# A transposed inverse by turning, and a last stage written out tile by tile

### What does this kernel compute?

```python
lhs = a_mat + jnp.eye(CHUNK, dtype=f32)          # unit lower triangular, per head and chunk
sol = lax.linalg.triangular_solve(lhs, rhs, left_side=True, lower=True, unit_diagonal=True)
...
x = x + merged @ w_out[l]                        # x2 of the kernel
h2 = rms_norm(x, norm_ffn[l])
x = x + hierarchical_moe(h2, ...)                # per token: gate0 * y0 + gate1 * y1
return rms_norm(x, norm_final)
```

### Which lines change?

In delta, `outer` forms only Y'M for X in levels 1 to 5. Y is then the transpose of the whole new X: four transposes on TensorE (`turn_x`), placed behind the next level's `middle`, and an unmasked copy by VectorE. Level 6 forms M'Y as before. The gate products are dealt out anew, still 72 a chunk, and some ScalarE and TensorE steps change places. x2 (8.4 MB) is read into SBUF during the experts, two tiles after each four experts' weights. The last stage is written out for its 16 tiles without loops: no x2 loads, no copies of gates and destinations, and the final scaling of odd tiles goes to ScalarE and GpSimd.

```diff
                 pe.wait_ge(e["m_copied"], n * ND + l)
                 pe.wait_ge(e["y_step"], n * NY + l)
+                if l < ND:
+                    each(pe, p0, Y[:, p, :, :], M).then_inc(e["x_mm"], 1)
+                else:
+                    each(pe, p1, M, Y[:, p, :, :]).then_inc(e["y_mm"], 1)
+
+            def turn_x(n, l):
+
+                pe.wait_ge(e["y_step"], n * NY + l)
                 if l == 1:
                     pe.wait_ge(e["pt_done"], n + 1)
-                if l < ND:
-                    each(pe, p0, Y[:, p, :, :], M).then_inc(e["x_mm"], 1)
-                each(pe, p1, M, Y[:, p, :, :]).then_inc(e["y_mm"], 1)
+                turn(pe, p1, X).then_inc(e["x_turned"], 1)
 
...
                 gram(n)
-                stream.products(pe, 8)
+                stream.products(pe, 6)
                 if t >= 0:
                     new_values(t)
                 turn_a(n)
-                stream.products(pe, 8)
+                stream.products(pe, 6)
                 turn_v(n)
                 if t >= 0:
                     use_values(t)
-                stream.products(pe, 8)
+                stream.products(pe, 6)
                 for l in range(1, LEVELS):
                     middle(n, l)
-                    stream.products(pe, 6)
+                    if l > 1:
+                        turn_x(n, l - 1)
+                    stream.products(pe, 5)
                     outer(n, l)
-                    stream.products(pe, 2)
-                    if l == 4 and t >= 0:
+                    stream.products(pe, 4)
+                    if l == 5 and t >= 0:
                         turn_o(t, n)
...
             def copy_m(n, l):
                 act.wait_ge(e["m_done"], n * ND + l)
-                if n * ND + l > 1:
-                    act.wait_ge(e["y_mm"], n * ND + l - 1)
+                if l > 1:
+                    act.wait_ge(e["x_mm"], n * (ND - 1) + l - 1)
+                elif n:
+                    act.wait_ge(e["y_mm"], n)
                 act.activation(M[:, :, :], p2[:, :, :], ACT.Copy).then_inc(e["m_copied"], 1)
...
                 key_part(n)
                 if t >= 0:
                     copy_values(t)
-                stream.copy(act, GROUPS * r)
                 copy_m(n, 1)
                 if t >= 0:
                     square(t)
+                stream.copy(act, GROUPS * r)
                 copy_m(n, 2)
                 if t >= 0:
                     deviation(t)
                 copy_m(n, 3)
+                copy_m(n, 4)
                 stream.copy(act, GROUPS * r + 1)
-                copy_m(n, 4)
                 copy_m(n, 5)
...
                     dve.wait_ge(e["x_mm"], n * (ND - 1) + l)
                     dve.wait_ge(e["x_step"], n * NX + l)
                     dve.copy_predicated(X[:, :, :], mask(c.below, l), p0[:, :, :]).then_inc(e["x_step"], 1)
-                dve.wait_ge(e["y_mm"], n * ND + l)
-                dve.wait_ge(e["y_step"], n * NY + l)
-                dve.copy_predicated(Y[:, n % 2, :, :], mask(c.above, l), p1[:, :, :]).then_inc(e["y_step"], 1)
+                    dve.wait_ge(e["x_turned"], n * (ND - 1) + l)
+                    dve.wait_ge(e["y_step"], n * NY + l)
+                    dve.tensor_copy(Y[:, n % 2, :, :], p1[:, :, :]).then_inc(e["y_step"], 1)
+                else:
+                    dve.wait_ge(e["y_mm"], n + 1)
+                    dve.wait_ge(e["y_step"], n * NY + l)
+                    dve.copy_predicated(Y[:, n % 2, :, :], mask(c.above, l), p1[:, :, :]).then_inc(e["y_step"], 1)
...
+                for s in range(TILES):
+                    t = i * TILES + s
+                    sp.dma_start(x2_all[:, bass.ds(t, 1), :], x2_dram[bass.ds(t, 1)].rearrange("a p d -> p a d")).then_inc(x2_in, 16)
+            sp.wait_ge(x2_in, NT * 16)
...
+            for t in range(NT):
+                sp.wait_ge(e["odd_ready"] if t % 2 else e["even_ready"], t // 2 + 1)
+                sp.dma_start(out[t], res[:, t % B, :]).then_inc(stored[t % B], 16)
             for p in range(B):
...
+                sp.wait_ge(stored[p], NT // B * 16)
         @block.gpsimd
         def _(pool):
...
+            def last_product(t):
+                pool.wait_ge(e["scaled"], t // 2 + 1)
+                if t >= B:
+                    pool.wait_ge(stored[t % B], t // B * 16)
+                pool.tensor_tensor(res[:, t % B, :], scaled_row[:, :], nl[:, :], ALU.mult).then_inc(e["odd_ready"], 1)
+            for t in range(NT):
+                if t >= B:
+                    pool.wait_ge(e["summed"], t - B + 1)
+                for s in range(2):
+                    pool.indirect_dma_start(out=ys[:, t % B, s, :], out_offset=None, in_=y_rows,
+                                            in_offset=bass.IndirectOffsetOnAxis(ap=c.dest[:, t, s:s + 1], axis=0)).then_inc(y_in[t % B], 16)
+                if t == B - 1:
+                    pool.wait_ge(nl_in, 16)
+                done = t - B
+                if done > 0 and done % 2:
+                    last_product(done)
+            for t in range(NT - B, NT):
+                if t % 2:
+                    last_product(t)
         @block.scalar
         def _(act):
...
+            def scale(t):
+                act.wait_ge(e["rs_done"], t + 1)
+                if t > 1:
+                    act.wait_ge(e["odd_ready"], t // 2)
+                act.activation(scaled_row[:, :], sum_[:, t % B, :], ACT.Copy, scale=rs[:, t:t + 1]).then_inc(e["scaled"], 1)
+            for t in range(NT):
+                act.wait_ge(e["summed"], t + 1)
+                act.activation(junk[:, :], sum_[:, t % B, :], ACT.Square, accum_out=ss[:, t:t + 1]).then_inc(e["squared"], 1)
+                act.wait_ge(e["squared"], t + 1)
+                act.activation(sd[:, t:t + 1], ss[:, t:t + 1], ACT.Sqrt, scale=1.0 / D, bias=c.eps[:, 0:1]).then_inc(e["sd_done"], 1)
+                if t and (t - 1) % 2:
+                    scale(t - 1)
+            scale(NT - 1)
         @block.vector
         def _(dve):
...
+            def add(t):
+                dve.wait_ge(y_in[t % B], t // B * 32 + 32)
+                dve.scalar_tensor_tensor(out=one[:, t % 2, :], in0=ys[:, t % B, 0, :], scalar=c.gates[:, t, 0:1], in1=x2_all[:, t, :], op0=ALU.mult,
                                          op1=ALU.add).then_inc(e["half"], 1)
                 dve.wait_ge(e["half"], t + 1)
...
+                if t >= B:
+                    dve.wait_ge(e["squared"], t - B + 1)
+                    if t % 2:
+                        dve.wait_ge(e["scaled"], (t - B) // 2 + 1)
+                    else:
+                        dve.wait_ge(e["even_ready"], (t - B) // 2 + 1)
+                dve.scalar_tensor_tensor(out=sum_[:, t % B, :], in0=ys[:, t % B, 1, :], scalar=c.gates[:, t, 1:2], in1=one[:, t % 2, :], op0=ALU.mult,
                                          op1=ALU.add).then_inc(e["summed"], 1)
...
+            def finish(t):
+                dve.wait_ge(e["sd_done"], t + 1)
+                dve.reciprocal(rs[:, t:t + 1], sd[:, t:t + 1]).then_inc(e["rs_done"], 1)
+                if t % 2 == 0:
+                    dve.wait_ge(e["rs_done"], t + 1)
+                    if t >= B:
+                        dve.wait_ge(stored[t % B], t // B * 16)
+                    dve.scalar_tensor_tensor(out=res[:, t % B, :], in0=sum_[:, t % B, :], scalar=rs[:, t:t + 1], in1=nl[:, :], op0=ALU.mult,
+                                             op1=ALU.mult).then_inc(e["even_ready"], 1)
+            dve.wait_ge(nl_in, 16)
+            for t in range(NT):
+                add(t)
+                if t:
+                    finish(t - 1)
+            finish(NT - 1)
```

More of the change, by code:

```diff
@@ L985, in delta_rule @@
         ins, z_in, dn_in, o_out = ph.sems("ins", 2), ph.sem("z_in"), ph.sem("dn_in"), ph.sems("o_out", 2)
-        names = ("made", "q_read", "ks", "gram", "turned_k", "turned_v", "vn", "nA", "m_done", "x_mm", "y_mm", "o_acc", "pv", "o_turned",
+        names = ("made", "q_read", "ks", "gram", "turned_k", "turned_v", "vn", "nA", "m_done", "x_mm", "x_turned", "y_mm", "o_acc", "pv", "o_turned",
                  "expd", "kd", "vn_copied", "m_copied", "osq_done", "sd_done",
@@ L2056, in _, with experts @@
             do(dve.tensor_copy(c.place_token[:, :], places[:, 0:NB]))
-def experts(nc, c, h2_rows, w13, w2, y_dram):
+def experts(nc, c, h2_rows, w13, w2, y_dram, x2_dram, x2_all):
     KE = DE // P
+    TILES = NT * SLOTS // N_EXP
     with Phase(nc, "moe") as ph:
@@ L2076, in experts @@
         none, cleared, none_ready = ph.sb("none", [P, D]), ph.sem("cleared"), ph.sem("none_ready")
+        x2_in = ph.sem("x2_in")
         block = ph.block()
@@ L2313, in _, with combine @@
             copy_y(last * SLOTS + 3, 1)
-def combine(nc, c, x2_dram, y_rows, nl_row, out):
+def combine(nc, c, x2_all, y_rows, nl_row, out):
     B = 4
@@ L2321, in combine @@
         nl = ph.sb("nl", [P, D])
[L2322 to L2328, removed]
+        ys = ph.sb("ys", [P, B, 2, D])
```

(20 more changed lines are left out.)

### Where does the old version spend its time?

How to read it: one execution, slowest core, us unless ns; L and a number is a source line. 1 busy time by engine, 2 the same in 40 slices (tenths; PEclk the granted TensorE clock), 3 DMA queues, 4 the chain that set the end, 5 groups by cost and what they waited for, 6 DMA issues and landing times. The chain is left out here.

```text
span 3592.9 us, 43145 instructions
## 1 busy us (share of the span) xinstructions
PE 3255.4 (91%) x15900; PEld 2526.3 (70%) x15901; DVE 1397.0 (39%) x1944; ACT 1087.2 (30%) x1743; POOL 625.9 (17%) x488
## 2 busy tenths in 40 slices
PE   5899999999699999998999998999898599999970
PEld 4677888888589999987888887877787344444430
DVE  6544385486434444433233232344322411111117
ACT  4455211111133333323444443337332011111113
POOL 3110111111322221211101100044321110010004
PEclk8999999999899999998999999999999699999995
DMA  2212211221223333214122211543332456896439
GB/s 112 91 54 70 71 59 59 75 71 49 86 87 81 88 95 80 81 53 179 62 80 74 80 59 72 195 146 119 113 123 94 187 195 243 315 347 235 160 122 374
DMA packets 164060, 443.15 MB, mean 123 GB/s; under 512 B 13360, under 2 KB 70720, under 8 KB 147936
## 3 DMA queue, kind: packets, MB, share of 16 engines
q1 hardware_dynamic: 137760, 345.90, 28.5%
q0 software_dynamic: 16928, 61.52, 4.6%
q10 hardware_dynamic: 9216, 33.56, 2.3%
HBM read 310.12 MB, written 130.81 MB: 123 GB/s over the span
## 5 line engine op out<-in xcount | busy, mean ns | idle before, releaser
L145 PE MATMUL front_pp<-h_hi,front_w_hi 128*128 128x512 f32 (+1 forms) x1152 | 455.9, 396 | 24.9 <-POOL h_lo L483 24.9
L146 PE MATMUL front_pp<-h_lo,front_w_hi 128*128 128x512 f32 (+1 forms) x1152 | 451.6, 392 | 0.0
L147 PE MATMUL front_pp<-h_hi,front_w_lo 128*128 128x512 f32 (+1 forms) x1152 | 451.4, 392 | 0.0
L2159 PE MATMUL moe_pu<-moe_wa,moe_xT 128*128 x832 | 368.6, 596 | 4.6 <-issue 2.9
L583 DVE SCALAR_TENSOR_TENSOR front_work<-front_work,front_taps 128x2048 f32<-128x2048 f32 x120 | 312.5, 2604 | 4.3
L2159 PEld LDWEIGHTS moe_pu<-moe_wa,moe_xT 128*128 128x128 f32 x832 | 158.9, 191 | 205.2 <-issue 205.2
L145 PEld LDWEIGHTS front_pp<-h_hi,front_w_hi 128*128 128x128 f32 (+1 forms) x1152 | 217.2, 189 | 74.7 <-POOL h_lo L483 19.3
L146 PEld LDWEIGHTS front_pp<-h_lo,front_w_hi 128*128 128x128 f32 (+1 forms) x1152 | 217.4, 189 | 48.3 <-issue 1.9
L147 PEld LDWEIGHTS front_pp<-h_hi,front_w_lo 128*128 128x128 f32 (+1 forms) x1152 | 217.1, 188 | 47.2
L487 POOL TENSOR_TENSOR front_w_lo<-front_raw,front_w_hi 128x1024 fp32r<-128x1024 f32 x37 | 110.9, 2998 | 700.9 <-ACT front_w_hi L379 700.9
L2178 PE MATMUL moe_py<-moe_wb,moe_prodT 128*128 x416 | 194.8, 611 | 37.8 <-issue 22.8
(11 more groups left out here) (349 smaller groups left out, 6198.7 us busy)
## 6 DMA issues: line engine op xcount, KB each, us to landing
moe_wa<-in_w_dram SPq DMA_DIRECT2D x32, 2048.0 KB, 10.9
moe_wb<-in_w_dram SPq DMA_DIRECT2D x32, 1024.0 KB, 6.9
y_blocks<-moe_y ACTq DMA_DIRECT2D x52, 512.0 KB, 6.0
mix_gate<-wide SPq DMA_DIRECT2D x48, 512.0 KB, 3.9
wide<-front_work SPq DMA_DIRECT2D x20, 1024.0 KB, 6.5
front_raw<-in_w_blocks_dram SPq DMA_DIRECT2D x37, 512.0 KB, 4.3
kept<-front_work SPq DMA_DIRECT2D x12, 1024.0 KB, 6.4
delta_qkv<-kept SPq DMA_DIRECT2D x48, 256.0 KB, 11.6
```

The source lines that it names most:

```text
L145: eng.matmul(out, w_hi(k), x_hi(k), start=(k == 0), stop=False)
L146: eng.matmul(out, w_hi(k), x_lo(k), start=False, stop=False)
L147: last = eng.matmul(out, w_lo(k), x_hi(k), start=False, stop=(k == n - 1))
L2159: last = pe.matmul(pu[:, p, :], xT[:, p, k * P:(k + 1) * P], wa[:, bass.ds(slot, 1), k, :].rearrange("p a n -> p (a n)"), start=(k == 0), ...
```

### How fast was the old version?

| | |
|---|---|
| profiled execution | 3594.54 us, span 3592.9 us |
| busy share | PE 91%, PEld 70%, DVE 39%, ACT 30%, POOL 17% |
| mean granted TensorE clock | 0.957 |
| delta's levels, first and last instruction that touches Y | 938.4 and 1605.8 us |
| first DMA of the last stage | 3500.16 us |
| GpSimd subtraction, 128x1024 (L923) | 2386 ns mean |

### Faster or slower?

Faster: a run takes 1.1% less time than it did.

The changed kernel takes 3554.1 us, median of 4 runs (3552.1 to 3555.2), beside 3594.3 us: a ratio of 0.9886, 95% interval 0.9871 to 0.9902, or 40 us. The chance given to that was 0.91, the range was 3547 to 3582 us, and the forecast 3565 us.

A forecast was written before the change was run, and what follows sets the result against it. Delta was taken as bound by TensorE, the last stage after the change by GpSimd. 3593.7 - 19 (delta) - 11 (last stage) + 1 gave about 3565 us, range 3547 to 3582.

The forecast's parts named there:

- TensorE's time: Delta, 80 levels: exchanging a 0.89 us product for 0.44 us of transposes saves 36 us, as TensorE's queue has no gap.
- the waits for X: Delta, next level's first product: four gate products cover X's copy too briefly, costing 0.15 to 0.2 us a level, 12 to 16 us.
- Y's longer chain: Delta: Y comes from a chain of transpose and copy, covered by five gate products, which just holds; no separate size given.
- a cost of 3 to 5 us: Delta: VectorE's differences for the next chunk may push one X copy per chunk, costing 3 to 5 us.
- 82 us and 11 off: Last stage: its 93 us fall to some 82 us, including the start and a longer last chain, a gain of 11 us.
- GpSimd binds alone: Last stage: GpSimd now binds, with four gathers of about 1.4 us and a 2.4 us product, 8 us a pair of tiles.
- the small cost: Experts' stage: x2's loads move in where TensorE is busy, delaying it by at most 3 us.
- The way to the other side: Delta's X, M, Y chain loses over 0.45 us a level; GpSimd's products keep the last stage long: about 3604 us; slower, chance 0.05.

### Why was the prediction right, and where it was not?

The direction held and the time lies in the range. The gain is 40 us where 29 were forecast. Of the 11 us more, 9 are delta's, which ends 28 us earlier where 19 were forecast. The main cause of the gain is TensorE's time in delta.

**Delta: TensorE's time is the main cause, as forecast.** TensorE had hardly a gap in delta (the trace of the kernel before has it busy for all of the 590 us from 1010 to 1600), and the change drops one 0.89 us product in each of 80 levels and adds a 0.44 us turn: 36 us. With that turn done by float32 matmuls against the identity, in the same order and with the same copies, the kernel took 3589.5 us, 35.4 us more than the changed kernel, and delta ended 7.3 us later than before the change. The Trainium skill's page "TensorE: Matmul & The Clock Gate" (Terms) has TensorE's transpose mode "4× faster for FP32"; the trace here differs and decides, with 0.89 us against 0.44, twice as fast as it is used here.

**Delta: the waits for X came about as forecast, 12 to 13 us where 12 to 16 were said.** With the second product gone, four gate products no longer cover the copy of X, and the loads of the next level's first product sit idle 0.35 us, of which about 0.2 is lost. The trace has this idle time at 23.9 us, against 6.9 before. It comes in 64 levels and not in all 80, as the turn of the output covers one wait in each chunk. Two runs on which TensorE has the same work bear the size out: with the gate products and ScalarE's steps in the new order but both products of a level kept, a chunk after the first took 39.76 us, and in the changed kernel with X turned by float32 matmuls 40.54, 0.78 us more, or 12.5 us in 16 chunks. Y's longer chain held as forecast: the product that needs Y starts 0.23 us after the last gate product before it (1324.39 and 1324.62 in the trace after), the pace of a gate product.

**Delta: two terms of the sum were wrong, so it gave 19 us and not 28.** The first is a cost of 3 to 5 us that was expected where VectorE's differences for the next chunk delay a copy of X. It did not come: the copy behind them starts at 1334.67 without a gap, and the load that waits for it is idle 0.33 us, as in the levels without them (0.34 and 0.35). The second is a gain that the sum left out, that of the new order of steps. Before, ScalarE copied a finished gate product and converted the next gate weights ahead of the fourth level's M, and TensorE waited for M: 0.28 us in each of 14 chunks, and 5.32 us in the first, where the weights were still on their way. With the new order of gate products and ScalarE's steps alone, the output's turn a level later and no transposes of X, the kernel took 3587.4 us, 6 to 7 us less than before, and the idle time put down to M fell from 9.2 to 2.6 us. Delta ended 6.1 us earlier there, and 4.4 us of that is the first chunk. So 36 - 12 + 6 is 30 us, and the next stage starts 28 us earlier. The other 2 us are in the changed kernel's first chunk, which takes 47.4 us where 46.6 were taken with the new order alone, although its levels have less to do. Its one wait for M is 3.1 us there, and behind it the granted clock is 0.57 from 992 to 996 us, against 1.00 with the new order alone. Which of the moved steps is worth how much was not tried.

**The last stage: the size was right, its cause half right.** Forecast were 82 us and 11 off; it takes 82.7 from its first DMA, against 92.7. The forecast step was that GpSimd binds alone, with four gathers and a product, 8 us a pair of tiles. GpSimd's own work is as long as that (a pair of 8.57 us has 0.56 us in which it waits for a row), but it does not bind alone, since its product also holds up VectorE's: the final product that overlaps it takes 3.37 us where the same operation otherwise takes 1.28. That fills VectorE (14.82 of 15 us) and delays the sums, which delay the row that GpSimd waits for. That the sum missed this and the stage still came out at 82.7 is in part luck, as the forecast had no term for the hold-up.

With all final products on VectorE the kernel took 3547.7 us and the stage 75.0. So the work handed to GpSimd cost 6 to 8 us, and the rest of the stage's rewriting, x2 kept on chip and no loops, is worth about 18; how much of it belongs to x2 and how much to the loops was not tried. The chain that ended last in the trace before speaks for x2, with three loads of it that are gone after, 38 us of the stage's 93:

```profile
3530.96 12.89 DMA comb_x<-x
...
3550.76 13.13 DMA comb_x<-x
...
3570.84 11.92 DMA comb_x<-x
```

The Trainium skill's page "SBUF — State Buffer" (Who interferes with whom) says that a VectorE instruction with two SBUF inputs contends with a GpSimd instruction that reads SBUF, and that the ports the two share are an exclusive lock. The trace agrees: VectorE's product, with two inputs in SBUF, ends 1.1 us after GpSimd's, as if nearly all of it had run only then.

**The experts: the small cost did not show.** Up to 3 us were set aside for x2's loads beside the weights; the span of the up projection is 639.6 us against 639.4.

**The way to the other side, 3604 us, did not come.** Given without a sum, it had the levels lose more than the 0.45 us that each saves, and GpSimd's products leave the last stage no shorter. The levels lost 12 to 13 us of 36, and GpSimd's part cost the stage 6 to 8 us of about 18.

### What carries over to other kernels?

Where TensorE's queue has no gaps, a float32 product that only yields a transpose of what is already there is worth replacing by transposes, but count what the dropped product had covered: here 12 of 36 us came back as a wait for VectorE. Look at a new order for gains as well as for harm, by the waits in the profile that it takes away, and list them one by one: here one wait of 5.32 us in the first chunk outweighed 14 of 0.28. Before handing half of a VectorE step to GpSimd, look whether the two will run at the same moment; here the step went from 1.28 to 3.37 us, and leaving all of it on VectorE was 6 us faster.

### What was not expected of the hardware?

A GpSimd product of 128x1024 took 2.34 us beside VectorE, no longer than the subtraction of that size in the page before (2.39 us); all of the collision fell on VectorE, which started 0.06 us later. GpSimd's first gather after the product, issued while VectorE's product was still running, took 1.79 us where the others took 0.94; with all final products on VectorE the first gather of a tile took 1.94, without any product on GpSimd, and the cause stays open. And VectorE's final product stayed at 1.28 us beside the gathers: it is GpSimd's arithmetic, not its issuing of DMAs, that held it up.
